# The first modulation blocks as rows on TensorE by quarters, kv and qa as two jobs over the halves of K, and qa's gate blocks later in the program

### What does this kernel compute?

```python
mod = (c @ w_ada[l] + b_ada[l])[:, None, :]          # c: 1 x 2048, w_ada: 2048 x 12288
shift1, scale1, gate1, shift2, scale2, gate2 = jnp.split(mod, 6, axis=-1)
h = rmsnorm(x, g_pre_mix[l]) * (1.0 + scale1) + shift1
proj = h @ w_in[l]
q_a, k_a, v_a, q_h, f_h, i_h, g_h, gate_a, gate_h = jnp.split(proj, splits, axis=-1)
...                                                   # attention, gated recurrence, two gates
x = x + gate1 * rmsnorm(y, g_post_mix[l])
h = rmsnorm(x, g_pre_ffn[l]) * (1.0 + scale2) + shift2
```

### Which lines change?

The first 4096 columns become eight blocks of 512, two for each quarter of the features (scale and shift), in ten buffers of two K tiles by 512 columns, 512 KB each, 64 loads as before. TensorE does the whole product: `first_rows` multiplies with a stationary operand of 32 columns (c in one, zeros in the others) and 512 moving columns, four matmuls at four column groups of 32, and a group of four uses up two stage buffers. ScalarE copies the rows out (`rows_out`), TensorE sums them over partitions (`first_sum`, four small matmuls), VectorE adds the bias. Raw loads of the first chunks are put between the stage loads.

kv and qa (4 and 16 chunks) become qkv1 and qkv2, ten chunks each: qkv1 takes the first half of K of all five column groups and needs quarters 0 and 1, qkv2 the second half and quarters 2 and 3. Their row groups stand after chunks of these jobs, and qkv2's sums are added in two steps. qa's two gate blocks are taken in m1 and gh, four loads and steps an iteration (`load_slow`, `slow_step`); their sums (`slow_sum`) come after the third chunk of the next job, and the accumulator is one. hg's first gate load waits for the stage buffers and X instead of qa's gate steps.

The diff, cut:

```diff
+            Job("qkv1", 1, [wide(w_in, 0, 8, c0) for c0 in (KA * P, 0, CW, 2 * CW, 3 * CW)], in_pairs=True),
+            Job("qkv2", 1, [wide(w_in, 8, 8, c0) for c0 in (KA * P, 0, CW, 2 * CW, 3 * CW)], in_pairs=True),
...
+        SLOW = {"m1": (0, (4, 7, 8, 10)), "gh": (1, (0, 4, 6, 7))}
...
+        FIRST_LOADS = (17, 19, 21, 23)
+        NEXT_LOADS = (33, 36, 39, 42, 45, 48, 51, 54, 57, 60)
...
+            for n in range(8 * ADA_FIRST):
+                b, k, s = FIRST_BLOCKS[n // 8], 2 * (n % 8), n % STAGES
+                if n >= STAGES:
+                    sp.wait_ge(stage_used, (n - STAGES) // 2 + 1)
+                sp.dma_start(stage[s][:, :, :], ada_v[:, k:k + 2, b * ADA_CB:(b + 1) * ADA_CB]).then_inc(staged[s], 16)
...
+                if n in NEXT_LOADS:
+                    p = NEXT_LOADS.index(n)
+                    load(jobs[0], 0, p, w_src(*ahead(jobs[0], 0, p, True)))
...
+            def load_slow(j, i, kk):
+                n = SLOW[j.name][0]
+                k = DT * n + 4 * i + kk
+                if is_first(i) and kk == 0:
+                    sp.wait_ge(ada_mm, j.m0 + j.iters * j.blocks)
+                    sp.wait_ge(gate_used, J["hg"].a0 + J["hg"].iters * len(J["hg"].ada))
...
             def load_gate(j, i, k):
-                if is_first(i) and j.a0 and k == 0:
+                if is_first(i) and k == 0 and j.name == "hg":
+                    sp.wait_ge(stage_used, 4 * ADA_FIRST)
+                    sp.wait_ge(nrm_out, 4)
+                if is_first(i) and k == 0 and j.a0:
                     sp.wait_ge(gate_used, j.a0)
+                    sp.wait_ge(slow_used, 2 * DT)
...
+            def rows_out(b):
+                act.wait_ge(stage_used, 4 * b + 4)
+                if b:
+                    act.wait_ge(ada_mm, b)
+                nc.scalar.activation(rows[:, :], pss[:, 2 + b % 2, :], ACT.Copy).then_inc(row_out, 1)
...
+            if runs("qkv1"):
                 def side(i, p, final):
+                    if p == 4:
+                        rows_out(4)
+                    if p == 8:
+                        rows_out(5)
+                job(J["qkv1"], side=side)
+                first_operand(2)
+                def side(i, p, final):
                     if p == 1:
+                        rows_out(6)
+                        rows_out(7)
+                        first_operand(3)
...
+            def slow_step(j, i, kk):
+                n = SLOW[j.name][0]
+                k = DT * n + 4 * i + kk
+                dve.wait_ge(slow_in[kk % 2], 16 * (8 * n + kk // 2 + 1) + i * 32)
+                if is_first(i) and kk == 0:
+                    dve.wait_ge(ada_mm, j.m0 + j.iters * j.blocks)
+                    ins = nc.vector.tensor_scalar(slow_acc[:, :], slow_w[kk % 2][:, :], ck, None, ALU.mult)
+                else:
+                    dve.wait_ge(slow_used, k)
+                    ins = nc.vector.scalar_tensor_tensor(slow_acc[:, :], slow_w[kk % 2][:, :], ck, slow_acc[:, :], ALU.mult, ALU.add)
...
+            def first_rows(b, *groups):
+                for t in groups:
+                    if t == 0 and b >= 2:
+                        pe.wait_ge(row_out, b - 1)
+                    for n in (8 * b + 2 * t, 8 * b + 2 * t + 1):
+                        pe.wait_ge(staged[n % STAGES], 16 * (n // STAGES + 1))
+                    for a in range(4):
+                        n = 8 * b + 2 * t + a // 2
+                        ins = mm(pss[32 * a:32 * a + 32, 2 + b % 2, :], c_rows[:, 4 * t + a, :],
+                                 stage[n % STAGES][:, a % 2, :], t == 0, t == 3)
+                    ins.then_inc(stage_used, 1)
...
+                    if p == 8:
+                        first_rows(5, 3)
+                    if p == 9:
+                        first_rows(6, 0)
+                        first_sum(5)
+                        first_rows(6, 1)
+                job(J["qkv1"], lambda g: X, ready, side)
...
+                    if p == 0:
+                        first_rows(6, 2)
+                    if p == 1:
+                        first_rows(6, 3)
+                        first_rows(7, 0)
+                        first_sum(6)
+                        first_rows(7, 1, 2, 3)
+                        first_sum(7)
...
+                        if p == 2 and is_first(i) and j.prev is not None and j.prev.slow:
+                            slow_sum(j.prev)
```

More of the change, by code:

```diff
@@ L39 @@
 RING = 4
-ADA_CB = 1024
-STAGES = 12
+ADA_CB = 512
+STAGES = 10
 GATE_CB = 512
 GATE_RING = 8
-FIRST_BLOCKS = (2, 0, 3, 1)
-FIRST_PE = tuple(n * 16 + k for n in range(4) for k in ((3, 7, 11) if n < 3 else (3, 6, 9, 12, 14)))
-FIRST_DVE = tuple(n for n in range(64) if n not in FIRST_PE)
+FIRST_BLOCKS = (4, 0, 5, 1, 6, 2, 7, 3)
 PAR = {}
@@ L359, in two_block_kernel @@
             G += j.iters * len(j.groups)
-            j.a0 = (m - ADA_FIRST) * DT
+            j.a0 = a
             j.blocks = len(j.ada) // DT
-            m += j.iters * j.blocks
+            m += j.iters * j.blocks + j.slow
+            a += j.iters * len(j.ada)
         J = {j.name: j for j in jobs}
@@ L580, in job_turn @@
                             load_gate(j, i, k)
-            for j in live:
-                all_turns(sp, j, job_turn, bool(j.ada))
+                    if j.slow and p in SLOW[j.name][1]:
+                        load_slow(j, i, SLOW[j.name][1].index(p))
+            for j in live[1:]:
+                all_turns(sp, j, job_turn, bool(j.ada or j.slow))
             if runs("dn2b"):
@@ L792, in side @@
                         ins.then_inc(S1["dupo"], 1)
-                job(J["qa"], side=side)
+                job(J["qkv2"], side=side)
             def one(a):
@@ L1169, in take_sum @@
                 dve.wait_ge(half_ready, group_no(j, i, g) + 1)
+                if j.name == "qkv2":
+                    here(nc.vector.tensor_tensor(dst, dst, half[:, b // 2, :, :], ALU.add))
+                    nc.vector.tensor_tensor(dst, psg[:, b:b + 2, 0:CW], dst, ALU.add).then_inc(ps_free, 1)
+                    return
                 nc.vector.tensor_tensor(dst, psg[:, b:b + 2, 0:CW], half[:, b // 2, :, :], ALU.add).then_inc(ps_free, 1)
@@ L1221, in turn @@
                             low(j, i, p)
-                        if j.ada and p == (14 if j.name == "hg" else 3) and (j.name == "hg" or not is_first(i)):
+                        if j.ada and p == (14 if j.name == "hg" else 3) and not is_first(i):
                             gate_result(j.m0 + j.blocks * i - 1)
@@ L1231, in turn @@
                                 gate_step(j, i, k)
+                        if j.slow and p in SLOW[j.name][1]:
+                            slow_step(j, i, SLOW[j.name][1].index(p))
+                        if p == 3 and is_first(i) and j.prev is not None and j.prev.slow:
+                            gate_result(j.prev.m0 + j.prev.iters * j.prev.blocks)
                         if side:
@@ L1240, in turn @@
                                 after(i, g)
-                all_turns(dve, j, turn, peel or bool(j.ada))
+                all_turns(dve, j, turn, peel or bool(j.ada or j.slow) or j.name == "wh")
                 if j.name == "out":
@@ new lines, in first_sum @@
+            def first_sum(b):
+                pe.wait_ge(row_out, b + 1)
+                if b >= 2:
+                    pe.wait_ge(ada_out, b - 1)
+                for t in range(4):
+                    o = 8 * b + 2 * t
+                    ins = mm(pss[:, (b + 1) % 2, o:o + 2], rows[:, t * P:(t + 1) * P], ones[:, 0:2])
+                ins.then_inc(ada_mm, 1)
+            pe.wait_ge(c_set, 1)
+            pe.wait_ge(ones_set, 2)
+            first_rows(0, 0, 1, 2)
+            norm_sum(sq1, (0,))
```

301 lines of the change are left out of this document (146 added, 155 removed).

### Where does the old version spend its time?

One profiled execution on the slowest core, in us unless ns is written; L12 is line 12 of the kernel. 1 busy time (PEld: TensorE's weight loads), 2 busy tenths in 40 slices (PEclk: granted clock), 3 DMA queues, 4 the chain that ended last, 5 costly groups with the idle time before them and its releaser, 6 DMA issues.

```text
span 2617.9 us, 42035 instructions
## 1 busy us (share of the span) xinstructions
PE 2542.7 (97%) x15000; PEld 2230.8 (85%) x15000; DVE 1832.6 (70%) x2265; ACT 1304.2 (50%) x1693; POOL 28.1 (1%) x32
## 2 busy tenths in 40 slices
PE   4899999999999999999999999999999999999999
PEld 4888888888787888888888877888888888888888
DVE  6789998777788555677555566566677774477774
ACT  1345566566455444444444444455555554455543
POOL 0000000000000000000000000030000000000000
PEclk9699999999999999999999999999999999999999
DMA  9799985555594666798666655644655556556565
GB/s 372 301 339 313 316 292 157 163 161 156 186 314 136 188 192 192 237 306 269 188 188 191 190 165 171 191 145 148 190 176 187 187 190 206 187 184 191 187 196 165
DMA packets 493560, 550.70 MB, mean 210 GB/s; under 512 B 18856, under 2 KB 450992, under 8 KB 493456
## 3 DMA queue, kind: packets, MB, share of 16 engines
q1 hardware_dynamic: 492032, 544.20, 64.2%
q0 software_dynamic: 1424, 5.13, 0.7%
HBM read 547.14 MB, written 2.11 MB: 210 GB/s over the span
## 4 chain that ended last, share of the span: by engine, by line
PE 79%; DVE 11%; issue 5%; ACT 3%; DMA 1%; SPq 1%; DVEq 0%; ACTq 0%
PE psg L1886 74%; PE pss L1886 4%; DVE w_lo L1211 2%; DVE gate_acc_mix L1198 2%; ACT w_hi L670 2%; DVE first_acc L1282 1%; SPq L540 1%; DMA stage<-in_w_ada 1%; DVE proj L1170 0%; DMA raw<-in_w_in 0%; DVE Pq L1419 0%; DVE decay L1421 0%; DVE decay L1408 0%; DVE decay L1407 0%; DVE masked L1433 0%
## 5 line engine op out<-in xcount | busy, mean ns | idle before, releaser
L1886 PE MATMUL psg<-X,w_hi 128*128 128x512 f32 x4512 | 1577.0, 394 | 8.2 <-DVE proj L1170 3.8
L1211 DVE TENSOR_TENSOR w_lo<-raw,w_hi 128x1024 fp32r<-128x1024 f32 x832 | 1008.1, 1228 | 609.2 <-ACT w_hi L670 599.7
L670 ACT ACTIVATE w_hi<-raw 128x1024 fp32r<-128x1024 f32 x832 | 867.7, 1057 | 805.8 <-PE psg L1886 748.3
L1886 PE MATMUL psg<-X,w_lo 128*128 128x256 f32 x4512 | 1249.3, 282 | 0.0
L1886 PEld LDWEIGHTS psg<-X,w_hi 128*128 128x128 f32 x4512 | 841.7, 188 | 184.7 <-issue 12.1
L1886 PEld LDWEIGHTS psg<-X,w_lo 128*128 128x128 f32 x4512 | 854.0, 189 | 12.5 <-issue 1.4
L1886 PE MATMUL psg<-hid,w_hi 128*128 128x512 f32 x1664 | 575.8, 392 | 0.2 <-issue 0.2
L1886 PE MATMUL psg<-hid,w_lo 128*128 128x256 f32 x1664 | 458.5, 280 | 0.0
L1886 PEld LDWEIGHTS psg<-hid,w_hi 128*128 128x128 f32 x1664 | 309.8, 188 | 66.3 <-issue 0.6
L1886 PEld LDWEIGHTS psg<-hid,w_lo 128*128 128x128 f32 x1664 | 312.6, 188 | 3.3
L664 ACT ACTIVATE half<-psg 128x512 f32<-128x512 f32 x204 | 118.4, 580 | 3.5 <-PE psg L1886 3.3
(11 more groups left out here) (306 smaller groups left out, 1539.7 us busy)
## 6 DMA issues: line engine op xcount, KB each, us to landing
raw<-in_w_in SPq DMA_DIRECT2D x212, 512.0 KB, 4.3
raw<-in_w_ffn_in SPq DMA_DIRECT2D x176, 512.0 KB, 4.3
raw<-in_w_up SPq DMA_DIRECT2D x176, 512.0 KB, 4.8
raw<-in_w_ffn_out SPq DMA_DIRECT2D x88, 512.0 KB, 4.5
raw<-in_w_down SPq DMA_DIRECT2D x88, 512.0 KB, 4.3
gate_w_mix<-in_w_ada SPq DMA_DIRECT2D x160, 256.0 KB, 4.8
stage<-in_w_ada SPq DMA_DIRECT2D x64, 512.0 KB, 9.9
raw<-in_w_out SPq DMA_DIRECT2D x64, 512.0 KB, 4.4
```

The lines of the kernel that those rows point to most:

```text
L670: nc.scalar.activation(w_hi[:, half_slot(j, p), :, :], raw[:, slot_of(j, p), :, :], ACT.Copy).then_inc(hi_ready, 1)
L1211: nc.vector.tensor_tensor(w_lo[:, hs, :, :], raw[:, slot_of(j, p), :, :], w_hi[:, hs, :, :].bitcast(F32), ALU.subtract).then_inc(raw_used, 1)
L1886: return nc.tensor.matmul(out_, l, r_, start=start, stop=stop)
```

### How long did it take before?

| | |
|---|---|
| three runs, median | 2622.33 us (2621.31 to 2623.19) |
| profiled execution's own time | 2620.23 us |
| its span in the trace | 2617.9 us |
| mean granted clock of TensorE | 0.988 |
| TensorE busy | 2542.7 us, 97% |
| VectorE, ScalarE busy | 1832.6 us (70%), 1304.2 us (50%) |
| DMA | 550.70 MB, mean 210 GB/s |
| jobs start on TensorE | kv 99.29, qa 122.73, hg 169.59, m1 385.31, gh 545.92, wh 657.01 us |

### What was expected?

TensorE, busy 97% of the span with weight matmuls, was taken as the bound; 14.5 - 4.0 + 0.7 + 9.3 + 2.5 + 3.3 + 1.0 = +27.3 on 2620.2 gave 2647.5, median 2650, range 2622 to 2674 (forecast's own 2632 to 2674).

### What happened to the run time?

Slower: a run takes 1.0% more time than it did.

The changed kernel takes 2649.73 us, the median of four runs (2647.93 to 2650.53), against 2622.2 (2621.31 to 2623.19) before: a ratio of 1.0103, 95% interval 1.0091 to 1.0115, or 27.5 us more. The profiled execution has a span of 2646.2 us, 28.3 more than before.

The account below looks back on a forecast made before the run.

Parts of the forecast that it names:

- The front, +14.5: Program start to hg: late refills in lockstep with TensorE delay hg from 169.6 to near 184 us, +14.5.
- The prices: Unit costs assumed throughout: warm chunk 2.78 us, half-clock first chunk 5.27, row group 1.06, sum 1.0, raw load 4.3.
- the rival of serial groups: Row groups on TensorE: column groups do not run together, a group costs 3.7 us; total 2693; chance 0.09.
- The 0.13 for a change of tiling: TensorE row group: estimated 0.13 us to change the tiling, added to 0.93 for 1.06 a group warm.
- my 43: Extra us if column groups ran serially: 2.7 more on about 16 groups on the path, +43.
- A hand-over: Handing over a quarter of X in the front: 3.4 us plus 0.4 for two small results, 3.8.
- hg, -4.0: hg's first iteration: gate load no longer waits for qa's gate steps, -3.1; qa's gate sum gone, -0.95.
- gh, 9.3 + 2.5 + 3.3: gh: hold for m1's sum +9.3, half clock in the next chunk +2.5, late slow steps in gh1 to gh3 +3.3.
- m1 and wh, 0.7 and 1.0: m1: sixteen extra VectorE steps, +0.7; wh: gets gh's sum, +1.0.
- The sum: All terms together: +27.3 us on the profiled execution's 2620.2, giving 2647.5; median forecast 2650.
- the front at +37: Upper bound of the front's term: refills at 9.9 us each instead of 4.3, +37.

Follow-up runs that it names:

- the first two moves: Changed kernel with row copies and X's third quarter ahead of qkv1's last two splits (2635.42 us); separately, the last quarter's ahead of qkv2's first two (2641.5 us).
- the one column group run: Changed kernel with all four matmuls of a row group in one column group of 32, row copies and sums on 32 partitions: 2702.43 us.
- putting the hold back alone: Changed kernel with one more SP wait: hg's first gate load waits until TensorE has done hg's first chunk: 2653.81 us.
- with the hold gone: Changed kernel with gh's four slow loads and steps moved from turns 0, 4, 6, 7 to 4, 5, 6, 7: 2642.8 us.
- the run with the front's first part: Changed kernel with block 5's row copy and X's third quarter moved ahead of qkv1's last two weight splits on ScalarE and VectorE: 2635.42 us.
- three moves: Changed kernel with gh's slow turns at 4, 5, 6, 7 and both front reorderings of row copies and X ahead of weight splits: 2623.72 us.
- the run with the free turns: Three moves, six raw loads one to three stages earlier, gh's slow steps at turns 4, 4, 5, 6 first, 0, 0, 4, 4 in later iterations: 2613.43 us.
- the first iteration's steps put back: As the run with the free turns, but gh's first iteration has its slow steps at turns 4, 5, 6, 7 again: 2617.79 us.

### Why was the prediction right, step by step?

**The front, +14.5: +18.2.** The mechanism is the one named, a chain of refills in which rows_out and X stand behind splits of late raw loads; the first two moves show it: for order alone, hg began 12.2 and 6.8 us sooner. The places came in order, each some us late. The third chunk began at 72.87, not 68.9: the last group ahead of quarter 1's sum ran at 66.43 and at half clock, where I had its stage, 33, land at 63. (Stage 33 belongs to block 4, not to quarter 1 as I called it, but its group does stand ahead of the sum.) The load, issued at 57.57, took 8.7 us to landing. The mean rate was nearly as assumed, 363 GB/s up to 63 us; so about 1 MB of what had moved when stage 33 landed belonged to loads behind it (estimate: 364 GB/s times 66.3 us, less the 23.0 MB up to stage 33). The ninth chunk began at 103.37, not 97.0, as its raw load came later still. After that the distance stayed and then shrank: qkv2 at 132.82, not 125.9, the last quarter at 159.77, not 155.5, hg at 187.83, not 184. The term was mis-sized by 3.7 us, as much as was lost at its first step, where I took loads to land in the order of their bytes and a warm group.

**The prices.** One reading was wrong: the 5.27 us of the earlier trace rows are not a chunk "after several idle us". TensorE had been busy ahead of it, with small fp32 matmuls of two columns, part of them already at half speed:

```profile
104.25 4.07 PE L1886 MATMUL pss<-par,stage 128*128 128x2 f32 x32
108.18 3.55 PE L1886 MATMUL pss<-ones,first_acc 128*128 128x2 f32 x16
```

The price held all the same at the third chunk, 5.3 us; qkv2's first took 4.5, and the ninth chunk, which I had taken as warm, took 5.4. A row group took 1.06 to 1.07 at full clock, 1.93 at half, as set; the rival of serial groups would have given 3.62. The 0.13 for a change of tiling was a guess that fitted. By the one column group run it would have cost more than my 43, about 53. A hand-over took 3.75 to 3.82 of TensorE's time. A raw load took 4.06 in gh's chain and 4.4 in the median. The Trainium skill's fit (DMA: Bandwidth & Descriptors, Anatomy of one DMA — SWDGE (gpsimd) path), which the page gives for loads issued from GpSimd, makes 3.2, an estimate. For loads of this size from SP's queue it marks the fastest ones of the trace after, which took 3.2; their median is 4.4.

**hg, -4.0: -4.2.** Both parts are there: in the first iteration TensorE's waits fell by 3.1 us (3.46 to 0.38) and its busy time by 1.03, and putting the hold back alone brings back 2.5 of the waits.

**gh, 9.3 + 2.5 + 3.3: 10.3.** m1's sum came 11.9 us after gh's start, as worked out, and w_lo ended 18.8 after it where 20 was predicted. This made +7.5 in the first iteration, not 9.3 on the head products and 2.5 for one chunk at half clock: TensorE met three waits of 1.0 to 2.2 us inside the first iteration, together 4.4; beside the sum's 1.0, the remaining 2.0 are mostly half clock, granted from 586.6 to 590.0. The half clock is in the 7.5 and not on top of it, and the wait of several us that I had named ahead of gh1's head matmuls did not come. The three later iterations grew by 1.1, 1.6 and 0.1, together 2.8, near the 3.3 for the late steps; the 1.1 of the second is in part still the hold, as with the hold gone it was 0.4.

**m1 and wh, 0.7 and 1.0: 1.8 and 1.9.** wh's first iteration grew by 3.4 (13.27 to 16.69) and its third fell by 1.5 (12.94 to 11.46), which was not followed up. The 3.4 are gh's sum, 0.95; a wait for VectorE of 2.64 us instead of 1.70, as gh's last slow steps delay what it waits for; and half clock behind that wait, about 1.6 (16.69 with it, and 15.12 without it in the run with the front's first part). I had placed the delay in gh's own iterations and forgot that the last one's falls into wh; the clock I had not reckoned with. In m1, 1.5 of it is the clock, below.

The sum was 27.3 and the span rose by 28.3. The errors of the terms, +3.7, -0.2, +1.1, -4.8 and +0.9, cancel for the most part: the total is closer than the working deserves, and that is luck. The range has a slip too: the front at +37 instead of +14.5 makes an upper bound of about 2672, not 2674.

### What carries over to other kernels?

When work moves from a wait that is shared to an order that is written out, follow each engine's queue to the next thing that must be ready, not only the work: here three moves, two of steps on ScalarE and VectorE and one of loads and steps on SP and VectorE, with no work taken away, gave back 26 of 27.5 us. A step that needs the result of a later turn must not stand ahead of the loads and splits of the turns between, and a step that is to fill idle time belongs at the turn where its engine waits, not at the turn that is convenient. Done so, and with the raw loads a little earlier, the same row groups and quarters take 2613.43, 0.3% below the kernel before, of which up to 1.6 us are the clock in wh.

### What was not expected of the hardware?

Four column groups of 32 run nearly side by side: 1.06 us against 3.62 for the same eight records in one group, 3.4 times.

The length of a wait does not tell whether half clock follows it. In m1, before, TensorE idled 2.73 us ahead of the second iteration and went on at full clock:

```profile
429.12 0.49 PE L1886 MATMUL psg<-X,w_hi 128*128 128x512 f32 x1 [2.73 <-DVE proj L1170]
```

After, the wait at this place was 0.2 us longer (440.48 to 443.44), and the next 3.3 us ran at about half clock, 1.2 GHz instead of 2.4; the iteration's first chunk with its head matmuls took 6.92 us instead of 5.44. But in seven of the eleven kernels with slow steps in m1 the wait was shorter than before, 2.46, and half clock followed there too. First the window of the changed kernel, then the wait and the window of the run with the free turns:

```profile
443.44:446.74 3.30, 3.30 (x10) 2.82 (x11) 1.78 (x3) 3.06 (x5) 0.00 (x0) 0.51 0.23 49
...
420.54 0.59 PE L1944 MATMUL psg<-X,w_hi 128*128 128x512 f32 x1 [2.46 <-DVE proj L1222]
...
420.54:424.00 3.46, 3.46 (x11) 2.97 (x12) 1.93 (x3) 3.23 (x5) 0.00 (x0) 0.54 0.22 55
```

In wh's first iteration the same wait, at the same place, went both ways: with the free turns, then with the first iteration's steps put back, the wait and the 3.3 us behind it:

```profile
657.51 0.50 PE L1944 MATMUL psg<-hgrn_x,w_hi 128*128 128x512 f32 x1 [1.99 <-DVE hgrn_x L1511]
...
660.13 0.56 PE L1944 MATMUL psg<-hgrn_x,w_hi 128*128 128x512 f32 x1 [1.99 <-DVE hgrn_x L1511]
...
657.51:660.81 3.30, 3.30 (x19) 2.92 (x20) 0.65 (x1) 2.53 (x5) 0.00 (x0) 1.00 0.07 20
660.13:663.43 3.30, 3.30 (x11) 2.84 (x12) 0.66 (x1) 2.30 (x4) 0.00 (x0) 0.54 0.08 27
```

The iteration took 14.46 us in the one and 16.03 in the other. What decides is not shown by these runs. A difference of about 1.5 us between two orders can be this alone, so look at the granted clock behind each wait before crediting the order.
